# Gate and up products of a mixture of experts, one expert at a time on two column tiles

**Profiler page.** How to read it: one execution, slowest core, us unless ns; L and a number is a source line. 1 busy time by engine, 2 the same in 40 slices (tenths; PEclk the granted TensorE clock), 3 DMA queues, 4 the chain that set the end, 5 groups by cost and what they waited for, 6 DMA issues and landing times.

```text
span 819.8 us, 10835 instructions
## 1 busy us (share of the span) xinstructions
PE 772.5 (94%) x4659; PEld 406.9 (50%) x4663; DVE 271.2 (33%) x513; ACT 162.6 (20%) x356; POOL 54.4 (7%) x65
## 2 busy tenths in 40 slices
PE   4799999999999999998889999999999999999976
PEld 2265646785534444344243746788653444334423
DVE  0203185525322323212232304871542223321223
ACT  3210115403211111020022101360321111011101
POOL 0040060100100000000000003300010000000000
PEclk9899999999999999999999999999999999999999
DMA  8998459996999999999999945339569999999991
GB/s 353 387 359 329 183 203 406 383 406 283 425 428 428 429 426 428 428 428 426 424 411 388 380 167 205 111 117 422 214 277 430 428 428 428 427 428 424 430 395 54
DMA packets 41089, 289.41 MB, mean 353 GB/s; under 512 B 3336, under 2 KB 5696, under 8 KB 23632
## 3 DMA queue, kind: packets, MB, share of 16 engines
q1 hardware_dynamic: 39312, 285.30, 84.9%
q0 software_dynamic: 1488, 3.31, 1.2%
q10 hardware_dynamic: 240, 0.08, 0.0%
HBM read 286.31 MB, written 2.37 MB: 352 GB/s over the span
## 4 chain that ended last, share of the span: by engine, by line
PE 87%; DVE 4%; DMA 4%; issue 3%; POOL 1%; SPq 1%; ACT 0%; DVEq 0%; ACTq 0%
PE ps L1046 28%; PE ps L1068 14%; PE ps L710 14%; PE ps L964 7%; PE ps L604 4%; PE ps L1032 4%; PE ps L722 3%; DMA ring<-in_w_in 3%; PE ps L1079 3%; PE ps L1055 1%; PE ps L840 1%; DMA gbc<-in_b_fgate 1%; PE ps L865 1%; PE ps L666 1%; PE ps L897 1%
## 5 line engine op out<-in xcount | busy, mean ns | idle before, releaser
L1046 PE MATMUL ps<-ring,xe 128*64 128x512 f32 x720 | 208.4, 607 | 10.1 <-issue 10.1
L1046 PEld LDWEIGHTS ps<-ring,xe 128*64 128x64 f32 x720 | 66.6, 140 | 128.9 <-issue 128.9
L710 PE MATMUL ps<-ring,hT 128*128 128x512 f32 (+1 forms) x320 | 126.8, 556 | 2.1 <-DMA ring<-in_w_in 1.8
L1068 PE MATMUL ps<-ring,ex 128*32 128x512 f32 x736 | 100.6, 603 | 1.8 <-ACT ex L1422 1.8
L710 PEld LDWEIGHTS ps<-ring,hT 128*128 128x128 f32 x320 | 61.0, 192 | 65.2 <-issue 60.0
L1046 PE MATMUL ps<-beside,xe 128*64 128x512 f32 x208 | 70.2, 594 | 2.6 <-issue 2.6
L1844 DVE COPY ye<-ps 64x512 f32<-64x512 f32 x16 | 10.9, 683 | 157.4 <-PE ps L1068 157.4
L1068 PEld LDWEIGHTS ps<-ring,ex 128*32 128x32 f32 x736 | 28.8, 111 | 58.8 <-issue 57.7
L964 PE MATMUL ps<-hT,ring 128*128 128x256 f32 x256 | 57.1, 381 | 0.0
L1828 DVE RECIPROCAL ex<-ex 128x512 f32<-128x512 f32 x16 | 53.6, 3353 | 0.6
L964 PEld LDWEIGHTS ps<-hT,ring 128*128 128x128 f32 x256 | 48.0, 190 | 7.2 <-issue 0.8
(11 more groups left out here) (260 smaller groups left out, 744.0 us busy)
## 6 DMA issues: line engine op xcount, KB each, us to landing
ring<-in_w_mod SPq DMA_DIRECT2D x24, 2048.0 KB, 12.7
ring<-in_w_e_up SPq DMA_DIRECT2D x23, 2048.0 KB, 21.4
ring<-in_w_e_down SPq DMA_DIRECT2D x23, 2048.0 KB, 23.1
ring<-in_w_e_gate SPq DMA_DIRECT2D x22, 2048.0 KB, 22.2
ring<-in_w_in SPq DMA_DIRECT2D x10, 2048.0 KB, 22.7
beside<-in_w_e_gate SPq DMA_DIRECT2D x8, 2048.0 KB, 21.9
beside<-in_w_e_down SPq DMA_DIRECT2D x7, 2048.0 KB, 18.6
beside<-in_w_e_up SPq DMA_DIRECT2D x5, 2048.0 KB, 20.3
```

What stands on the lines that cost most here:

```text
L710: mm = pe.matmul(bank[:, 0:width], hT[:, k, b * P:(b + 1) * P], w[:, k, :], start=(k == 0), stop=(k == KD - 1))
L1046: mm = pe.matmul(bank[64 * j:64 * j + 64, :], xe[:, k, c:c + PLACES], w[j][:, k, :], start=(k == 0), stop=(k == KD - 1))
L1068: mm = pe.matmul(bank[32 * g:32 * g + 32, :], hidT[:, k, c:c + SLOTS], w[j][:, k, half * 512:(half + 1) * 512], start=(k == 0), stop=(k == ...
```

**Old kernel.**

- time, median of 3 (range): 816.45 us (816.34 to 822.8)
- profiled execution, its own time: 821.67 us
- its span: 819.8 us
- TensorE matmul busy: 772.5 us, 94%
- share of PE in the chain of waits: 87%
- of it gate and up products (L1046): 28% of the span
- down products (L1068): 14% of the span
- bytes moved, mean rate: 289.41 MB, 353 GB/s
- idle time of TensorE ahead of L1046: 12.7 us in 6 waits, longest 2.7 us

**Reference program.**

```python
hid = jax.nn.silu(jnp.einsum('nd,edf->nef', xt, w_gate)) * jnp.einsum('nd,edf->nef', xt, w_up)
hid = hid * gates.astype(hid.dtype)[..., None]
y = jnp.einsum('nef,efd->nd', hid, w_down)
```

**Change tried.** The gate (and up) products of one expert are made after the other's. The 512 columns of one expert's weights are cut in two halves of 256, which take the two column tiles; expert j's results stand in columns 256j to 256j+255 of the bank, its second half of columns in the lower 64 partitions. After the first expert's products a semaphore `first_read` tells SyncE that this block was read. `hid` is written in order instead of interleaved, and w_down is loaded with row k*128+p on partition p (four runs of 4 KB) instead of rows 4p to 4p+3 (one run of 16 KB); the down products and `spill` follow.

```diff
@@ -401,6 +401,7 @@
                 "spill_turn", "spill_landed", "spill_pick", "spill_gathered", "spill_in", "spill_hidden", "spill_exp",
                 "spill_silu", "spill_act", "spill_turned", "spill_cols", "spill_down", "spill_back"))
         y_out, kv_out, m0_clear, eps_set = sem("y_out"), sem("kv_out"), sem("m0_clear"), sem("eps_set")
+        first_read = sem("first_read")
 
         def full(eng, key):
 
@@ -479,11 +480,14 @@
             w_out = t["w_out"].rearrange("l (k p) n -> l p k n", p=P)
             w_gate = t["w_e_gate"].rearrange("l e (p k) n -> l e p k n", p=P)
             w_up = t["w_e_up"].rearrange("l e (p k) n -> l e p k n", p=P)
-            w_down = t["w_e_down"].rearrange("l e (p k) n -> l e p k n", p=P)
+            w_down = t["w_e_down"].rearrange("l e (k p) n -> l e p k n", p=P)
 
             def expert_read(l, p, i):
 
-                full(sp, ((("gate", p), ("gate", p), ("up", p), ("up", p), ("down", p, 1), ("down", p, 1))[i], l))
+                if i in (0, 2):
+                    sp.wait_ge(first_read, 2 * PAIRS * l + 2 * p + i // 2 + 1)
+                else:
+                    full(sp, (("gate", p) if i == 1 else ("up", p) if i == 3 else ("down", p, 1), l))
 
             def was_read(key):
 
@@ -1036,15 +1040,18 @@
                 def into_hidden(p, u):
 
                     key = ((("gate", "up")[u], p), l)
-                    w = [landed(("expert", l, p, 2 * u + j)).rearrange("p (k n) -> p k n", k=KD) for j in range(2)]
                     bank = begin(key)
-                    for k in range(KD):
-                        if p % 2 == 0 and u == 0 and k % 2 == 0:
-                            taken(pe, (("gather", p // 2, k // 2), l))
-                        for j in range(2):
-                            c = (p % 2 * 2 + j) * PLACES
-                            mm = pe.matmul(bank[64 * j:64 * j + 64, :], xe[:, k, c:c + PLACES], w[j][:, k, :],
-                                           start=(k == 0), stop=(k == KD - 1))
+                    for j in range(2):
+                        w = landed(("expert", l, p, 2 * u + j)).rearrange("p (k n) -> p k n", k=KD)
+                        c = (p % 2 * 2 + j) * PLACES
+                        for k in range(KD):
+                            if p % 2 == 0 and u == 0 and j == 0 and k % 2 == 0:
+                                taken(pe, (("gather", p // 2, k // 2), l))
+                            for h in range(2):
+                                mm = pe.matmul(bank[64 * h:64 * h + 64, 256 * j:256 * j + 256], xe[:, k, c:c + PLACES],
+                                               w[:, k, 256 * h:256 * h + 256], start=(k == 0), stop=(k == KD - 1))
+                        if j == 0:
+                            mm.then_inc(first_read, 1)
                     done(key, mm)
 
                 def turn_hidden(p):
@@ -1064,8 +1071,8 @@
                         for k in range(KF):
                             for g in range(4):
                                 j, b = g % 2, (g // 2 + p) % 2
-                                c = j * PLACES + b * SLOTS
-                                mm = pe.matmul(bank[32 * g:32 * g + 32, :], hidT[:, k, c:c + SLOTS],
+                                c = k // 2 * PLACES + b * SLOTS
+                                mm = pe.matmul(bank[32 * g:32 * g + 32, :], hidT[:, 2 * j + k % 2, c:c + SLOTS],
                                                w[j][:, k, half * 512:(half + 1) * 512], start=(k == 0), stop=(k == KF - 1))
                         done((("down", p, half), l), mm)
 
@@ -1832,8 +1839,7 @@
                     dve.sem_inc(free((("gate", p), l)), 1)
                     key = (("up", p), l)
                     bank = full(dve, key)
-                    dve.tensor_tensor(hid[:, :, :].rearrange("p k q -> p q k"), bank[:, :].rearrange("p (q k) -> p q k", k=KF),
-                                      ex[:, :].rearrange("p (q k) -> p q k", k=KF), ALU.mult).then_inc(free(key), 1)
+                    dve.tensor_tensor(hid[:, :, :].rearrange("p k q -> p (k q)"), bank[:, :], ex[:, :], ALU.mult).then_inc(free(key), 1)
                     if p == 0:
                         for i in (1, 3):
                             key = (("scat", i), l)
@@ -1873,8 +1879,8 @@
                     dve.wait_ge(spill_silu[l], m + 4)
                     dve.tensor_tensor(some, ps[2][0:PLACES, :], some, ALU.mult).then_inc(spill_silu[l], 1)
                     dve.wait_ge(spill_silu[l], m + 5)
-                    dve.tensor_tensor(hid[0:PLACES, :, :].rearrange("p k q -> p q k"), ps[3][0:PLACES, :].rearrange("p (q k) -> p q k", k=KF),
-                                      some.rearrange("p (q k) -> p q k", k=KF), ALU.mult).then_inc(spill_act[l], 1)
+                    dve.tensor_tensor(hid[0:PLACES, :, :].rearrange("p k q -> p (k q)"), ps[3][0:PLACES, :], some,
+                                      ALU.mult).then_inc(spill_act[l], 1)
                     dve.wait_ge(spill_turned[l], n)
                     dve.tensor_copy(shid[:, :, :].rearrange("p k c -> p (k c)"), ps[1][:, 0:KF * PLACES]).then_inc(spill_cols[l], 1)
                     dve.wait_ge(spill_down[l], n)
```

**Outcome.** Change in run time: +0.84%.

The changed kernel takes 824.28 us (median of 14 runs, 823.52 to 827.09), the kernel before in the same comparison 817.58 us (14 runs); the ratio is 1.0084, with a 95% interval of 1.007 to 1.0098. The change makes the kernel slower by 0.8%, or 6.7 us.

The account below looks back on a forecast made before the run. The prediction took the weights' transfers to bound the expert stages, nearly level with TensorE. It summed -6 us (at most 5 in layer 1, about 1 in layer 0) and +3 us for short runs to -3 us: 813 us, range 806 to 820.

Parts of the forecast that it names:

- The expert stage ends on the transfers: Expert stages: weights' transfers and TensorE run nearly level, transfers win; the last w_down block, near 801 us, bounds the down products.
- The short runs cost 1.4 to 3.4 us a layer, about 3 us in all: w_down loads, 4 KB runs instead of 16 KB: 2 to 5% slower on 14 blocks of 4.9 us; +3 us in the sum.
- Freeing an expert's block after half of the gate products moves layer 1's stream 3.4 us earlier, and layer 0 gains 1 us: Start of layer 1's experts: queue dry about 5 us, next issue 3.4 us earlier; layer 0, not dry there, gains about 1 us.
- TensorE's two waits ahead of the last gate and up products mostly go, and this is a gain up to the last landing: Layer 1's last pair: waits of 2.56 and 2.70 us mostly go; with the earlier stream, layer 1 gains at most 5 us.
- The -6 us of the sum: Expert stages: at most 5 us gained in layer 1 from fewer waits and the earlier stream, about 1 us in layer 0.
- Twice the number of 256-wide products is nearly free: Gate and up products: 224 ns each against 215, up to 9 us in all, but inside TensorE's slack against the transfers.
- The strongest way to the other side, 821 us: Expert stages: short runs cost the full 5% in both layers and the 224 ns pitch isn't absorbed; about 821 us.

**Why the prediction was wrong.**

The forecast was 813 us, 3 us faster; the change cost 6.7 us (824.28 against 817.58 us). The main cause is the load of w_down in runs of 4 KB instead of 16 KB. Through most of the expert stages the transfer engines have no idle time, and with the short runs they moved 419 to 420 GB/s instead of 427 to 428. The last w_down block of each layer then landed later, and the down products waited for it. With the short runs alone on the old kernel the time was 824.88 us against 818.04, and with the long runs put back in the changed kernel it fell from 824.28 to 817.75 us.

Two steps of the sum failed: the gain from removing TensorE's waits, which was a cost, and the price of the short runs, which was put at less than half.

The steps, one by one:

- **The expert stage ends on the transfers.** Right. A lower rate of the queue came out in the time, whatever the order of the products. Between the traces of the changed kernel with long runs and with short runs, the last w_down block landed at 410.0 and 414.2 us in layer 0, and at 796.5 and 804.4 us in layer 1.
- **The short runs cost 1.4 to 3.4 us a layer, about 3 us in all.** Right in mechanism, and this term failed in its size: 6.5 us in all. The slowdown was within the estimate: the rates give about 5% on w_down, the upper end of the 2 to 5% taken. But 1.4 to 3.4 us a layer are 2.8 to 6.8 us for two layers, and the sum put in +3 us, the low end, without a reason; the runs measured the high end. The Trainium skill ("DMA: Bandwidth & Descriptors", section "Why small descriptors are slow (HBM only)") names a fixed cost of about 3 cycles a packet beside one cycle for 32 bytes. The trace counts each run as one packet, so by that page it would be 131 cycles for 4 KB against 128.75 for a quarter of 16 KB, an estimate of 1.7%. The rates here give about 5%, and the measurement decides.
- **Freeing an expert's block after half of the gate products moves layer 1's stream 3.4 us earlier, and layer 0 gains 1 us.** Right: the issue came 3.5 us earlier, and taking the early free away cost 4.0 us with either length of run. In the traces with and without it, the last w_down block of layer 0 landed 0.5 us earlier (short runs) and 0.95 us (long runs), that of layer 1 3.9 and 4.4 us.
- **TensorE's two waits ahead of the last gate and up products mostly go, and this is a gain up to the last landing.** This step failed. The -6 us of the sum held about 1.6 us for it (at most 5 us in layer 1, less the stream's 3.4), an upper bound taken as the value. The waits for gate and up did fall, from 12.7 to 3.8 us in the trace. But the last w_down block of layer 1 lands at 800.8 us with the old order and at 800.9 us with the new order alone, so the saved time came together in one wait of 4.7 to 5.1 us ahead of the last down products of each layer. In that wait the granted clock fell to 0.50, which is 1.2 GHz, and the down products took 8.7 to 9.8 us over four kernels with the new order; before, they took 7.07 us in layer 1 and 8.70 us in layer 0. The order alone, without the short runs and the early free, took 821.7 us, 3.7 us more than before. With matmuls of zeros put in the wait it took 818.21 us, and the changed kernel 821.22 instead of 824.28 us. The Trainium skill has this pattern ("TensorE: Matmul & The Clock Gate", section "HAM oscillation — how this bites in real kernels"): a wait for a transfer between two bursts of matmuls lets the clock drop, and the next burst starts slow. These traces agree: behind a wait of 4.68 us the products took 9.29 us, the first 4 us of them at a granted clock of 0.50, and 7.08 us at 1.00 where the wait was filled.
- **Twice the number of 256-wide products is nearly free.** Right: 13.96 us against 13.88 us for one pair's gate and up products.
- **The strongest way to the other side, 821 us.** It named the short runs at their full 5%, and so the main cause, but joined it to the pitch of the narrow products instead of the clock. Its figure is not what its terms add up to: -6, +6.8 and up to +9 us on 816.45 us make about 826 us.

The sum as measured: +6.5 us for the runs, +3.7 us for the order, -4.0 us for the early free, 6.2 us over the 818.04 us of the kernel before beside these runs. The forecast had +3 and -6.

One thing stays open. The zeros raise the mean clock to 0.993, above the 0.989 of the kernel before, which has falls of its own. In its trace, a long execution, the up products behind waits of 2.6 to 2.7 us took 8.7 to 8.8 us instead of 7.1, three times, and the last down products of layer 0 8.70 us:

```profile
400.82 8.78 PE L1046 MATMUL ps<-ring,xe 128*64 128x512 f32 x32 [2.63 <-issue]
...
412.28 8.70 PE L1068 MATMUL ps<-ring,ex 128*32 128x512 f32 x64 [0.89 <-ACT ex L1422]
```

Of 44 executions of the kernel before, the 21 with a mean clock of 0.990 or more took 817.4 us on average, and the 5 under 0.987 took 821.3 us, but how many falls each had no trace shows. So part of the order's 3.7 us may be that the old kernel's short waits are often let through, while the long one was let through in no trace of the new order. With its two long waits filled the new order is level with the old one as that runs, falls included (818.21 against 818.0 us); against an old kernel without falls it was not measured, and a small cost of its own is not ruled out.

**What to carry to other kernels.**

Where the transfer engines are saturated and the consumer runs level with them, the length of the contiguous run is a price on the path, even at 4 KB: multiply it by all blocks of the saturated stretch, in each stage. Removing waits ahead of the last landing gained nothing here; it gathered them into one longer wait, and on TensorE that wait cost the clock of the burst behind it. Filling the wait with 4.3 us of matmuls into a free bank, a little less than the wait itself, took back 3.1 and 3.5 us.

**What was not expected of the hardware.**

- From 16 KB to 4 KB a run, all loads being full blocks of 2 MB from one queue, the rate went from 426 to 428 GB/s down to 418 to 422 in the saturated windows, with a third of the bytes in the short runs. SyncE's issue of a gate block to the ring then took up to 20.3 us instead of 0.43, while the transfer engines had no idle time.
- The down products of the last pair, 64 instructions, took 7.1 us behind a wait filled with zeros, and 8.7 to 9.8 us behind empty waits of 4.7 to 5.1 us. In the kernel before they took 7.07 us in layer 1 and 8.70 us in layer 0, both behind 0.89 us, so the last wait alone does not tell what the clock will be. The fall outlasts the wait: 9.29 us is more than 7.08 us by 2.2 us, for 4.68 us of idle.
- VectorE's product `hid` took 0.69 us written in order and 1.06 us written interleaved, for 128x512; it lies between the up products and the turn, which began 0.37 us sooner for it. At the end of each layer of the changed kernel this went into the wait for w_down.
